# Eight-core encoder layer on Trainium2: the first half of x loaded ahead of w_ada, first squares summed on TensorE, products of the first norm interleaved with the modulation terms on VectorE

## What was changed

Loads: ScalarE's queue issues only the even chunks of the first half of x and SyncE's queue the odd ones, ahead of all `w_ada` blocks; `b_ada` and the gains go between the two groups of `w_ada` blocks. The FFN's first up weights, issued at once before, wait for block 0 of the second group, and the next ones for block 6 of it and for the second modulation sum.

Sums of squares: VectorE no longer adds them. ScalarE writes each 128x512 square into one of four buffers, and TensorE adds all 8 chunks of a group in PSUM by f32 matmuls with ones: 16 matmuls in place of 2.

First norm: VectorE puts one product x times reciprocal root (128x512) behind each of the 16 modulation terms, into 16 buffers of their own. When shift and scale are known, ScalarE modulates the even pieces and VectorE the odd ones. The terms of the other seven modulation vectors start a little later in the first FFN and take three more places in its down projection.

The diff, without its blank lines:

```diff
--- before.py
+++ after.py
@@ -132,9 +132,14 @@
     ADP = [view(OFF_FREE + 16 * K + i * 4 * K, F32, [1024]) for i in range(11)]
     ADP += [view(OFF_FREE + 84 * K + i * 4 * K, F32, [1024]) for i in range(5)]
-    ACCA = [view(OFF_FREE + 122 * K + i * 4 * K, F32, [1024]) for i in range(2)]
+    ACCA = view(OFF_FREE + 122 * K, F32, [1024])
+    ACCF = [view(OFF_FREE + (76 + i * 4) * K, F32, [1024]) for i in range(2)]
+    SQ0 = [view(OFF_FREE + (106 + i * 2) * K, F32, [512]) for i in range(4)]
+    NM0 = [[view(OFF_FREE + (o + c * 2) * K, F32, [512]) for c in range(NCH)] for o in (118, 16)]
     ADS = [view(OFF_FREE + 126 * K + i * 4 * K, F32, [1024]) for i in range(2)]
     HTG = view(OFF_FREE, BF16, [NCH, 1024])
@@ -209,6 +214,7 @@
         return HTH[tt // 8][:, k, (tt % 8) * 128:(tt % 8 + 1) * 128]
+    CTL, ONL = sig('c_loaded'), sig('ones_loaded')
     CON, CONB, CON2 = sig('const_loaded'), sig('constb_loaded'), sig('const2_loaded')
     WAL = [[sig('wada_loaded%d_%d' % (g, k)) for k in range(NCH)] for g in range(2)]
     WSTL = [sig('wada_staged%d' % i) for i in range(2)]
@@ -227,7 +233,7 @@
     NSQ, NSS = sig('norm_square'), sig('norm_sum')
     NLN, NRS, NMU, HTD = sig('norm_ln'), sig('norm_rs'), sig('norm_mult'), sig('norm_ht')
-    NMUP = sig('norm_mult_pool')
+    NMUP, HTV = sig('norm_mult_pool'), sig('norm_ht_dve')
     UPA, UPB, SIL, GLU, DWN, RES = (sig('up_a'), sig('up_b'), sig('silu'), sig('glu'), sig('down'), sig('residual'))
@@ -268,9 +274,14 @@
     def sp_prologue(sp):
-        for dst, src in ((CT, cT_d), (ONESF, ones_d), (BADA, bada_d), (GAINS, gains_d)):
-            sp.dma_start(out=dst, in_=src).then_inc(CON.sem, CON.up('all', 16))
+        sp.dma_start(out=CT, in_=cT_d).then_inc(CTL.sem, CTL.up('in', 16))
+        sp.dma_start(out=ONESF, in_=ones_d).then_inc(ONL.sem, ONL.up('in', 16))
+        for c in range(1, NCH, 2):
+            sp.dma_start(out=XT[:, c, 0:1024], in_=x_v[:, c, 0:1024]).then_inc(XL[0][c].sem, XL[0][c].up('in', 16))
         for g in range(2):
+            if g:
+                for dst, src in ((BADA, bada_d), (GAINS, gains_d)):
+                    sp.dma_start(out=dst, in_=src).then_inc(CON.sem, CON.up('all', 16))
             for k in range(NCH):
                 i = g * NCH + k
                 sp.dma_start(out=ADP[i], in_=wada_d[i * 128:(i + 1) * 128, :]).then_inc(
@@ -290,12 +301,13 @@
                 sp.wait_ge(ADV.sem, ADV.at(((i - 2) // NCH, (i - 2) % NCH)))
             elif i == 2 * NCH:
-                sp.wait_ge(ADA.sem, ADA.at(1))
+                sp.wait_ge(HTD.sem, HTD.at(((0, 0), NCH - 2)))
+                sp.wait_ge(HTV.sem, HTV.at(((0, 0), NCH - 1)))
             sp.dma_start(out=ADS[i % 2], in_=wada_d[i * 128:(i + 1) * 128, :]).then_inc(
                 WSTL[i % 2].sem, WSTL[i % 2].up((g, k), 16))
     def act_x_loads(act):
-        for c in range(NCH):
+        for c in range(0, NCH, 2):
             act.dma_start(out=XT[:, c, 0:1024], in_=x_v[:, c, 0:1024]).then_inc(XL[0][c].sem, XL[0][c].up('in', 16))
     def pool_prologue(pool):
@@ -303,25 +315,31 @@
         pool.dma_start(out=RMB, in_=rmat_d).then_inc(CONB.sem, CONB.up('all', 16))
     def act_prologue(act):
-        act.wait_ge(CON.sem, CON.at('all'))
+        act.wait_ge(CTL.sem, CTL.at('in'))
         act.activation(out=SC, in_=CT, func=AF.Silu).then_inc(SIC.sem, SIC.up('silu'))
+    def acc_of(g):
+        return ACCF[g] if g < 2 else ACCA
     def dve_ada_term(dve, g, k):
-        acc = ACCA[g] if g < 2 else ACCA[0]
+        acc = acc_of(g)
+        i = g * NCH + k
         if g < 2:
             dve.wait_ge(WAL[g][k].sem, WAL[g][k].at('in'))
-            src = ADP[g * NCH + k]
+            src = ADP[i]
         else:
-            i = g * NCH + k
             dve.wait_ge(WSTL[i % 2].sem, WSTL[i % 2].at((g, k)))
             src = ADS[i % 2]
         if k == 0:
             if g == 0:
                 dve.wait_ge(SIC.sem, SIC.at('silu'))
-            if g >= 2:
-                dve.wait_ge(ADA.sem, ADA.at(0 if g == 2 else g - 1))
+            elif g == 2:
+                dve.wait_ge(HTD.sem, HTD.at(((0, 0), NCH - 2)))
+            elif g > 2:
+                dve.wait_ge(ADA.sem, ADA.at(g - 1))
             dve.tensor_scalar(out=acc, in0=src, scalar1=SC[:, 0:1], scalar2=None, op0=ALU.mult).then_inc(
                 ADV.sem, ADV.up((g, k)))
         else:
@@ -335,11 +353,61 @@
     def pe_ada(pe, g):
         pe.wait_ge(ADV.sem, ADV.at((g, NCH - 1)))
-        acc = ACCA[g] if g < 2 else ACCA[0]
+        acc = acc_of(g)
         for j in range(8):
             mm = pe.matmul(ada_ps(g)[:, j:j + 1], lhsT=acc[:, j * 128:(j + 1) * 128], rhs=ONESF[:, 0:1],
                            start=True, stop=True)
         mm.then_inc(ADA.sem, ADA.up(g))
+    def pe_prologue(pe):
+        pe.wait_ge(ONL.sem, ONL.at('in'))
+        for c in range(NCH):
+            for g in range(2):
+                pe.wait_ge(NSQ.sem, NSQ.at(((0, g), c)))
+                pe.matmul(ps(sum_bank(0, g)), lhsT=ONESF, rhs=SQ0[c % 2 * 2 + g], start=(c == 0),
+                          stop=(c == NCH - 1)).then_inc(NSS.sem, NSS.up(((0, g), NCH - 1 - c)))
+        for g in range(2):
+            pe_ada(pe, g)
+    def act_first_norm(act):
+        act.wait_ge(EPC.sem, EPC.at('set'))
+        for c in range(NCH):
+            for g in range(2):
+                x_ready(act, 0, g, c)
+                if c >= 2:
+                    act.wait_ge(NSS.sem, NSS.at(((0, g), NCH - 1 - (c - 2))))
+                act.activation(out=SQ0[c % 2 * 2 + g], in_=XT[:, c, tok(g)], func=AF.Square).then_inc(
+                    NSQ.sem, NSQ.up(((0, g), c)))
+        for g in range(2):
+            act_rs(act, 0, g)
+        act.wait_ge(MODS.sem, MODS.at(('na', 0)))
+        for g in range(2):
+            for c in range(0, NCH, 2):
+                act.wait_ge(NMU.sem, NMU.at(((0, g), c)))
+                act.activation(out=HTG[:, c, tok(g)], in_=NM0[g][c], func=AF.Identity, scale=NA[:, c:c + 1],
+                               bias=MOD[:, c:c + 1]).then_inc(HTD.sem, HTD.up(((0, g), c)))
+    def dve_first_norm(dve):
+        for g in range(2):
+            for k in range(NCH):
+                dve_ada_term(dve, g, k)
+                if k == 0:
+                    dve.wait_ge(NRS.sem, NRS.at(((0, g), 0)))
+                if g and k == 0:
+                    dve.wait_ge(ADV.sem, ADV.at((0, 3)))
+                dve.tensor_tensor(out=NM0[g][k], in0=XT[:, k, tok(g)], in1=FRS[g], op=ALU.mult).then_inc(
+                    NMU.sem, NMU.up(((0, g), k)))
+        dve_mod(dve, 0)
+        dve_mod(dve, 1)
+        dve.wait_ge(MODS.sem, MODS.at(('na', 0)))
+        for g in range(2):
+            for c in range(1, NCH, 2):
+                dve.wait_ge(NMU.sem, NMU.at(((0, g), c)))
+                dve.tensor_scalar(out=HTG[:, c, tok(g)], in0=NM0[g][c], scalar1=NA[:, c:c + 1],
+                                  scalar2=MOD[:, c:c + 1], op0=ALU.mult, op1=ALU.add).then_inc(
+                    HTV.sem, HTV.up(((0, g), c)))
     def dve_mod(dve, g):
         n, what = g // 3, g % 3
@@ -362,8 +430,8 @@
-    ADA_PLACES = ([(0, 'u', i) for i in range(1, 2 * NFC, 2)] + [(0, 'd', i) for i in range(2 * NCH) if i % 5 != 4]
-                  + [(1, 'u', i) for i in range(0, 2 * NFC - 2, 2)])
+    ADA_PLACES = ([(0, 'u', i) for i in range(5, 2 * NFC, 2)] + [(0, 'd', i) for i in range(2 * NCH)]
+                  + [(1, 'u', i) for i in range(0, 2 * NFC - 4, 2)])
     assert len(ADA_PLACES) == 7 * NCH
     ADA_TERM = {place: (2 + i // NCH, i % NCH) for i, place in enumerate(ADA_PLACES)}
     ADA_SUM = {(tg, kind, i + 2): g for (tg, kind, i), (g, k) in ADA_TERM.items() if k == NCH - 1}
@@ -405,7 +473,7 @@
         return FSTM if late(n, g) else FTM[g % 2] if early(n, g) else FTM[c % 2]
     def sum_bank(n, g):
-        return (7, 5)[g % 2] if late(n, g) else 6 + g if early(n, g) else 6
+        return (7, 5)[g % 2] if late(n, g) else 6 + g if early(n, g) else 4 if n == 0 and g == 1 else 6
     def act_square(act, n, g, c):
         x_ready(act, n, g, c)
@@ -502,9 +570,14 @@
                         pool.wait_ge(MGB.sem, MGB.at((NCH - 2, 3)))
                     else:
                         pool.wait_ge(WOM.sem, WOM.at((5 if j == 1 else 7, 3)))
+                elif j == 0:
+                    pool.wait_ge(WAL[1][0].sem, WAL[1][0].at('in'))
                 elif j == 1:
-                    pool.wait_ge(WAL[1][4].sem, WAL[1][4].at('in'))
+                    pool.wait_ge(WAL[1][6].sem, WAL[1][6].at('in'))
+                elif j == 2:
+                    pool.wait_ge(ADA.sem, ADA.at(1))
                 for dst, src in ((W1s[sl], w1_d[i]), (W3s[sl], w3_d[i])):
                     pool.dma_start(out=dst, in_=block_of(src, j, NCH)).then_inc(
                         W13L[sl].sem, W13L[sl].up((n, tg, j), 16))
@@ -516,18 +589,14 @@
                     pool.wait_ge(DWN.sem, DWN.at((n, 0, (j + 2) * 2 + 1, 1)))
                 elif n == 0:
```

(37 more changed lines are left out.)

## What the kernel has to compute

```python
mod = (silu(c) @ w_ada + b_ada).reshape(b, 9, 1, 1024)
sh1, sc1, g1, sh2, sc2, g2, sh3, sc3, g3 = [mod[:, i] for i in range(9)]
h = rmsnorm(x, norm_ffn1) * (1.0 + sc1) + sh1           # x is (8, 2048, 1024) f32
x = x + 0.5 * g1 * (silu(h @ w1) * (h @ w3)) @ w2       # d_ff = 2816
h = rmsnorm(x, norm_mix) * (1.0 + sc2) + sh2
x = x + g2 * token_mixing(h, positions, ...)
h = rmsnorm(x, norm_ffn2) * (1.0 + sc3) + sh3
x = x + 0.5 * g3 * swiglu(h, ffn2_w1, ffn2_w3, ffn2_w2)
```

## Baseline

| what | value |
|---|---|
| median of the timed runs | 1819.72 us |
| lowest of the timed runs | 1819.58 us |
| the profiled execution's own time | 1805.24 us |
| its span on the slowest core (core 7) | 1803.7 us |
| TensorE busy | 1667.7 us, 92% of the span |
| VectorE, ScalarE busy | 42%, 38% of the span |
| first half of x, issue to landing, median of its 8 transfers | 20.7 us |
| the 44 transfers of 512 KB of the first FFN's up weights over the whole span, median | 10.4 us |

### Its profile

How to read it: one execution, slowest core, us unless ns; L and a number is a source line. 1 busy time by engine, 2 the same in 40 slices (tenths; PEclk the granted TensorE clock), 3 DMA queues, 4 the chain that set the end, 5 groups by cost and what they waited for, 6 DMA issues and landing times.

```text
span 1803.7 us, 27284 instructions; the slowest of 8 cores (1795.8 to 1803.7 us)
## 1 busy us (share of the span) xinstructions
PE 1667.7 (92%) x9796; PEld 845.1 (47%) x9796; DVE 763.4 (42%) x1204; ACT 689.7 (38%) x1044; POOL 222.3 (12%) x302
## 2 busy tenths in 40 slices
PE   0699999999998899998998897999999999999999
PEld 0344444444443455545554674444444444444444
DVE  2644444444366624383336467434562222221111
ACT  1522111222247489966994256222342221211100
POOL 0000101001004200031003227000000010100100
PEclk9999999999999899999999998999999999999999
DMA  9866949567370100003001203422123363833733
GB/s 254 238 140 141 184 110 191 135 145 157 61 135 12 24 13 2 1 1 66 2 2 18 36 2 50 68 35 36 24 47 71 71 111 67 161 70 70 112 66 92
DMA packets 53731, 145.30 MB, mean 81 GB/s; under 512 B 11872, under 2 KB 14688, under 8 KB 53600
## 3 DMA queue, kind: packets, MB, share of 16 engines
q0 software_dynamic: 32960, 83.96, 29.0%
q1 hardware_dynamic: 19488, 55.40, 9.2%
q10 hardware_dynamic: 1152, 4.19, 0.9%
HBM read 214.90 MB, written 8.39 MB: 124 GB/s over the span
## 4 chain that ended last, share of the span: by engine, by line
PE 80%; ACT 7%; DVE 5%; issue 4%; SPq 1%; DMA 1%; POOL 1%; ACTq 0%; DVEq 0%; POOLq 0%
PE pp L579 17%; PE pp L550 16%; PE pp L556 16%; PE pp L1423 6%; ACT arena L1106 5%; PE pp L1018 5%; PE pp L1070 4%; PE pp L1463 3%; PE pp L1053 3%; PE pp L832 2%; PE pp L1444 2%; PE pp L1440 2%; DMA arena<-w_ada 1%; SPq L276 1%; PE pp L340 1%
## 5 line engine op out<-in xcount | busy, mean ns | idle before, releaser
L550 PE MATMUL pp<-arena 128*128 128x512 bf16 x1408 | 336.2, 380 | 7.1 <-ACT arena L485 4.4
L556 PE MATMUL pp<-arena 128*128 128x512 bf16 x1408 | 334.3, 380 | 0.0
L579 PE MATMUL pp<-arena 128*128 128x512 bf16 x1408 | 305.4, 379 | 0.0
L651 DVE TENSOR_TENSOR arena<-arena,pp 128x512 bf16<-128x512 f32 x176 | 120.9, 688 | 412.2 <-PE pp L556 401.2
L605 ACT ACTIVATE arena<-pp 128x512 f32<-128x512 f32 x176 | 104.8, 597 | 463.0 <-PE pp L550 463.0
L1106 ACT ACTIVATE arena<-pp 128x1024 bf16<-128x1024 f32 x256 | 239.1, 1044 | 11.8 <-PE pp L1053 11.6
L550 PEld LDWEIGHTS pp<-arena 128*128 128x128 bf16 x1408 | 137.8, 98 | 176.6 <-issue 14.2
L579 PEld LDWEIGHTS pp<-arena 128*128 128x128 bf16 x1408 | 137.8, 98 | 167.6 <-issue 3.4
L556 PEld LDWEIGHTS pp<-arena 128*128 128x128 bf16 x1408 | 138.2, 98 | 166.9 <-issue 1.9
L1070 PE MATMUL pp<-arena 128*128 128x129 bf16 x2048 | 164.5, 221 | 9.3 <-ACT arena L1106 6.9
L1070 PEld LDWEIGHTS pp<-arena 128*128 128x128 bf16 x2048 | 117.0, 98 | 71.5 <-issue 69.3
(11 more groups left out here) (146 smaller groups left out, 1423.1 us busy)
## 6 DMA issues: line engine op xcount, KB each, us to landing
arena<-w_ada SPq DMA_DIRECT2D x72, 512.0 KB, 9.1
arena<-f1w POOLq DMA_DIRECT2D x44, 512.0 KB, 10.4
arena<-f2w POOLq DMA_DIRECT2D x44, 512.0 KB, 8.5
outT<-arena SPq DMA_DIRECT2D x15, 512.0 KB, 5.7
arena<-f1w POOLq DMA_DIRECT2D x16, 384.0 KB, 13.6
arena<-f2w POOLq DMA_DIRECT2D x16, 384.0 KB, 11.8
arena<-f1w POOLq DMA_DIRECT2D x16, 320.0 KB, 16.7
arena<-w_in POOLq DMA_DIRECT2D x10, 512.0 KB, 5.7
```

Of the source, the lines that this page charges most:

```text
L550: mm = pe.matmul(ps(2 * q), lhsT=W1s[sl][:, k, fl * 128:(fl + 1) * 128], rhs=HTG[:, k, half * 512:(half + 1) * 512], start=(k == 0), stop= ...
L556: mm = pe.matmul(ps(2 * q + 1), lhsT=W3s[sl][:, k, fl * 128:(fl + 1) * 128], rhs=HTG[:, k, half * 512:(half + 1) * 512], start=(k == 0), s ...
L579: mm = pe.matmul(ps(4 + half), lhsT=W2s[j % 2][:, f, dl * 128:(dl + 1) * 128], rhs=GT[:, f, half * 512:(half + 1) * 512], start=(f == 0), ...
L651: dve.tensor_tensor(out=GT[:, f, half * 512:(half + 1) * 512], in0=SL[q], in1=ps(2 * q + 1), op=ALU.mult).then_inc(GLU.sem, GLU.up((n, tg, ...
```

## Expected

TensorE was taken to bound the kernel nearly throughout, so only an earlier steady run could pay: starting at 71 to 73 instead of 85.98 us, it saves 13 to 15 us, giving 1806 us, range 1799 to 1815.

## Timing with the edit

Change in run time: -0.79%.

The changed kernel took 1799.47 us in the median, the kernel before 1818.78 us; the ratio of the runs is 0.9921, with a 95% interval from 0.9897 to 0.9945. In a later comparison, where the kernel before took 1806.5 us in the median, the ratio came out as 0.9969 (0.9957 to 0.9981). Executions in which the cores of a die ran at a reduced clock are left out of all comparisons.

What follows compares the result with a forecast made beforehand.

Steps and rivals of the forecast that it cites:

- x in SBUF at 22 us: Loads at the start: x comes first, its 4.2 MB half at 195 GB/s, landing at about 22 us.
- the reciprocal root at 27 to 33: First norm: TensorE sums squares as chunks of x land, so the reciprocal root is there at 27 to 33 us.
- the last term at 57: VectorE before the first FFN: some 31 terms and products at 0.9 us, 28 us, end at about 57 us.
- the modulation at 61: First norm: shift and scale known at about 61 instead of 68.7 us, with half the 6.63 us of narrow matmuls gone.
- the steady run from 71 to 73 us: First up projection: TensorE's steady matmuls start some 10 us behind the modulation instead of 17.2, at 71 to 73 us.
- 33 us at worst for sixteen sums of squares on TensorE: First norm: sixteen sums, by 2.04 us for two passes, cost 33 us at worst, less if they overlap.
- from there TensorE's work is unchanged and I expect the lead to be kept: After the steady run's start: TensorE's work stays the same, so the 13 to 15 us saved last to the end.
- the forecast of 13 to 15 us: Whole kernel: total saving, from an earlier modulation and a shorter way from there to the steady run.

## Afterwards

### Why the prediction was right in size, and where it was wrong

**The main cause.** The change lets TensorE's steady run of matmuls begin 13 us earlier (72.0 instead of 85.2 us, median of the cores), and gives 6 us of that back in the first down projection, where three more streamed modulation terms make VectorE, and then TensorE, wait for w_ada blocks (the stretch from the steady run's start to the same point of the second up projection: 243.3 instead of 237.4 us). Everything behind takes as long as before (1479 us in both). The sum, 7 us, is the difference of the median spans, 1794.4 and 1801.5 us.

**The start was forecast right, step by step.** The prediction had x in SBUF at 22 us, the reciprocal root at 27 to 33, the last term at 57, the modulation at 61 and the steady run from 71 to 73 us. The trace has x at about 21, the root at 31.0, the last term at 57.7, the modulation at 61.9 and the steady run at 72.3 us, on the core whose rows it used. What the single parts are worth was measured by undoing them. With the loads in their old order (x beside w_ada, the first FFN weights issued at once) x came in at 36.7 us instead of 21, and 10.9 us of the lead were lost. With all sixteen modulations on ScalarE 3.6 us were lost. With the squares added on VectorE in place of TensorE nothing changed: the steady run began at 71.1 us against 71.2. The interleaving of products and terms was not undone by itself. One size in the working was far off without harm: it allowed 33 us at worst for sixteen sums of squares on TensorE, and the trace has 14.2 us for the thirteen that stand on the chain. So the order of the loads carries most of the lead, because the product with the reciprocal root can only go between the modulation terms if the root is there when the w_ada blocks arrive; with x late, VectorE ran its 27 us of terms and products from 42 us on instead of 31.

**The step that failed: "from there TensorE's work is unchanged and I expect the lead to be kept".** TensorE's work is unchanged, but not what it waits for. The prediction passed over the last part of the diff, where terms of the streamed modulation vectors move from 13 of 16 places of the first down projection to all 16. A place comes by every 4.75 us there (22 matmuls, of which 8 take 1.73 us). In the later part of that projection, with FFN weights arriving at the same time, a 512 KB block of w_ada takes 10.3 us to land (median on core 7, the same before the change; 3.9 us earlier in the projection). Two buffers take turns and a term takes VectorE 1.28 us, so, by an estimate from these numbers, a block can be used every (10.3 + 1.28) / 2 = 5.8 us. 4.75 us is less than that, and the terms fall further behind with each place; at 13 of 16 places the mean distance is 5.8 us, and the loads nearly keep up. VectorE's waits for these blocks came to 1.6 us before, 12.8 us after the change, and 5.2 us with the old spacing put back (core 7 for the first two, core 6 for the last). Then the narrow matmuls that sum the vector make TensorE wait (0.6 to 3.6 us on the eight cores of the profiled execution, up to 4.5 us in a later one), and on seven of the eight cores it runs on at half the clock. The run with the old spacing settles it: with nothing else changed back, no wait stood at that sum, the stretch took 238.0 us in the median and 237.4 us where nothing else waited, and the median span fell from 1802.3 us (the kernel before on the same chip) to 1789.2, that is by 13 us, nearly the whole lead of 14.2 us there. It was not the earlier start that caused the waits, for this kernel starts as early (71.3 us), while the kernel with the loads in their old order starts at 82.9 us and has them (a stretch of 243.8 us). The time with the old spacing, 1792.9 us, is of one execution, so the trace carries the verdict more than the time does.

**Why the timed difference was larger than the mechanism's 7 us.** In the first comparison the medians lie 19 us apart and the ratio says 14 us; in a later one the same two kernels are 5.6 us apart (0.9969, interval 0.9957 to 0.9981). In the first one the kernel before took 1817.6 to 1819.7 us, in two later ones 1804 to 1809, and its profile, from an execution of 1805.24 us, is of the latter sort. In three executions of the changed kernel (about 1810 us) two neighbouring cores had a lower mean clock and ended some 14 us behind most of the others; the one of the three that was profiled shows 0.81 of the clock on them for some 150 us in the token mixing. The kernel before may have had the same in its 1818 us, but that is not shown, as no profile was taken of such an execution. So the forecast of 13 to 15 us agrees with the first ratio by luck: the mechanism saves 13 us at the start and keeps 7, and the rest of the first difference is of unknown origin. The measured 1799.5 us lies only half a microsecond inside the forecast range of 1799 to 1815 us, which was counted from the 1819.7 us of the kernel before. Counted from the 1806.5 us of the later comparison, the same saving would have given 1792 to 1794 us, and the changed kernel took 1801.8 us.

**What stays open.** On some cores VectorE also waits at 92 to 97 us for the first streamed blocks, issued while the second half of x and FFN weights load, and TensorE with it, for up to 4.9 us. In the repeat of the changed kernel this cost one core 6.7 us, with the clock at 0.73 between 95 and 100 us. The kernel before has no such wait, and neither have the two kernels whose steady run begins later (at 75.6 us with all modulations on ScalarE, at 82.9 us with the old order of loads). That fits blocks which an earlier start outruns, but no run took the wait away by itself.

### What to carry to other kernels

When work is taken off the start, follow every wait for a stream (weights, blocks, buffers) through the next stage: compare the distance of its uses with the landing time plus the time of a use, over the number of buffers, in the stretch where the queues are full. A median of landing times over a longer stretch hides that: here blocks took 3.9 us in one part of a stage and 10.3 us in the next. A stage's length between two fixed points, taken on every core, shows a give-back of 6 us that the whole time hides. And undo the parts of a change one by one before crediting them: here one carried most of the gain, one some, one nothing, and a side edit cost nearly half.

### What the runs showed of the hardware

After a wait of only 2.5 us and 2.6 us of narrow matmuls TensorE was granted half its clock (0.50 from 290 to 295 us, core 7 after the change); with the terms spread, the same narrow matmuls without a wait ahead of them kept 1.00. The length of the wait alone does not decide it: in the same execution a wait of 0.64 us ahead of them on core 2 was followed by 0.50 of the clock (286 to 289 us), while one of 1.16 us on core 5 left it at 1.00 (285 to 295 us). The Trainium skill, "TensorE: Matmul & The Clock Gate", section "What's actually happening", says that the array's clock is halved by default and released by activity; the trace agrees, with 0.50 in that stretch and 1.00 again from 297 us on.

A 512 KB block of w_ada landed 3.9 us after its issue (median on core 7, 208 to 240 us after the change) when no FFN weights loaded beside it, and after 10.3 us (262 to 294 us) when they did.

The 0.81 of the clock on cores 6 and 7 between 1020 and 1060 us is neither of the two levels. The Trainium skill, "TensorE: Matmul & The Clock Gate", section "Seeing it yourself", tells of a peak-current limiter that "takes the whole die to K/N = 13/16" (0.8125). The level agrees, the extent doesn't: core 4, of the same die, was granted 1.00 in the same 40 us, and in the other two such executions of the changed kernel it was again one pair of neighbouring cores (2 and 3, 0 and 1) whose mean clock was lower (0.962 or 0.963 against 0.976 to 0.980).
